# K and V tiles multiplied among the small level products of a chunked recurrence, with the forget gate's softplus moved

## The edit

PE now multiplies seven of the eight contraction steps of one tile among the level products: K's tile 0 among those of tile 0, K's tile 2 among tile 1's, V's tile 0 among tile 2's, V's tile 2 among tile 3's. One step stands after L, two after each of the first three heads' products. The eighth stays where the whole tile was. V's and Q's banks are swapped between 6 and 7. ACT's softplus of the forget gate moves from the item `ff` to the start of `("hgrn", 1)`, and DVE's operations that use it move from `ff` to after tile 2's attention.

```diff
@@ banks
-                grp(f"fv{item[1]}", 6 + item[1] % 2, "dve")
+                grp(f"fv{item[1]}", 6 + (item[1] + 1) % 2, "dve")
-                grp(f"fq{item[1]}{item[2]}", 6 + (item[2] + 1) % 2, "act")
+                grp(f"fq{item[1]}{item[2]}", 6 + item[2], "act")
@@ ScalarE
-                if item[0] == "ff":
+                if item == ("hgrn", 1):
                     taken(act, "ff")
                     alink(act, A.activation(ssel[0:8, 0:TOK], cf[0:8, 0:TOK], ACT.Abs))
...
@@ VectorE
                 read("dve", "lpT", V.tensor_copy(lf[0:8, SEQ:SEQ + PAST], bank[2][0:8, 0:PAST]))
+
+            def fox_logf():
                 dve.wait_ge(s_ln, HGH + 1)
...
                     if i + 1 < NTILE:
                         attention(i + 1)
+                    if i == 1:
+                        fox_logf()
                     if 0 < i + 2 < NTILE:
                         operands(i + 2)
@@ TensorE
-            def token_major(name, i, b):
+            def token_major(name, i, b, ks=range(KT)):
                 w = wslot(name, HW)
-                begin(f"{name}{i}")
-                for k in range(KT):
+                if ks[0] == 0:
+                    begin(f"{name}{i}")
+                for k in ks:
...
-                end(f"{name}{i}", ins)
+                if ks[-1] == KT - 1:
+                    end(f"{name}{i}", ins)
...
+            among = {0: ("fk", 0), 1: ("fk", 2), 2: ("fv", 0), 3: ("fv", 2)}
+
+            def project_among(i, ks):
+                if i in among:
+                    name, tile = among[i]
+                    if ks[0] == 0 and tile == 0:
+                        loaded(pe, name)
+                    token_major(name, tile, 6 + (tile + (name == "fv")) % 2, ks)
...
                     end(f"L{i}", ins)
+                project_among(i, range(0, 1))
                 for c, nm in enumerate(("Da", "Db")):
...
                         h = 2 * c + hh
+                        if h:
+                            project_among(i, range(2 * h - 1, 2 * h + 1))
...
-                    token_major("fk", item[1], 6 + item[1] % 2)
+                    token_major("fk", item[1], 6 + item[1] % 2, range(7 if item in among.values() else 0, KT))
...
-                    token_major("fv", item[1], 6 + item[1] % 2)
+                    token_major("fv", item[1], 6 + (item[1] + 1) % 2, range(7 if item in among.values() else 0, KT))
```

More of the change, by code:

```diff
@@ L1024, in _ @@
                     read("act", f"fq{h}{c}", A.copy(fqT[:, h, c * HALF:(c + 1) * HALF],
-                                                    bank[6 + (c + 1) % 2][:, 0:HALF]))
+                                                    bank[6 + c][:, 0:HALF]))
                 if item[0] == "hgrn":
@@ L1467, in _ @@
                     filled(dve, f"fv{i}")
-                    b = bank[6 + i % 2]
+                    b = bank[6 + (i + 1) % 2]
                     if i < 4:
@@ L1930, in _ @@
                 if item[0] == "fk":
-                    if item[1] == 0:
-                        loaded(pe, "fk")
-                    token_major("fk", item[1], 6 + item[1] % 2)
+                    token_major("fk", item[1], 6 + item[1] % 2, range(7 if item in among.values() else 0, KT))
                 elif item[0] == "fkT":
@@ L1948, in _ @@
                 elif item[0] == "fv":
-                    if item[1] == 0:
-                        loaded(pe, "fv")
-                    token_major("fv", item[1], 6 + item[1] % 2)
+                    token_major("fv", item[1], 6 + (item[1] + 1) % 2, range(7 if item in among.values() else 0, KT))
                 elif item[0] == "fq":
@@ L1954, in _ @@
                         loaded(pe, "fq")
-                    feature_block("fq", *item[1:], 6 + (item[2] + 1) % 2)
+                    feature_block("fq", *item[1:], 6 + item[2])
                 else:
```

## The computation

```python
h = rms_norm(x, gain) * (1.0 + scale_m) + shift_m
hq, hf, hi, hg, fq, fk, fv, ff = jnp.split(h @ w_in, IN_SPLITS, axis=-1)

def hgrn_chunk(S, q, k, v, logf):             # first mixer, 4 heads x (128x128) state
    b = jnp.cumsum(logf, axis=1)
    o_inter = jnp.einsum('blhk,bhkv->blhv', q * jnp.exp(b), S)
    decay = jnp.exp(jnp.where(causal, b[:, :, None] - b[:, None, :], -jnp.inf))
    att = jnp.einsum('bthk,bshk,btshk->bhts', q, k, decay)
    o_intra = jnp.einsum('bhts,bshv->bthv', att, v)
    S_new = jnp.exp(b[:, -1])[..., None] * S + jnp.einsum(
        'bshk,bshv->bhkv', k * jnp.exp(b[:, -1:] - b), v)
    return S_new, o_intra + o_inter

# second mixer, 8 heads x 64: softmax(q k^T / 8 + c_q - c_k) v
logf = jax.nn.log_sigmoid(ff + f_bias)        # the forget gate
c = jnp.cumsum(logf, axis=1)
```

## Baseline

| what | value |
|---|---|
| time, median of three runs | 743.01 us |
| the profiled execution's own time, and its span | 741.67 us, 739.9 us |
| busy in the span: PE, PE weight load, DVE, ACT, POOL | 672.9, 438.5, 371.5, 213.6, 207.6 us |
| mean granted TensorE clock | 0.976 of full speed |
| DMA share of 16 engines, and GB/s, from 500 to 600 us (experts) | 1.02, 415 GB/s |
| PE from 170 to 176 us (tile 0's level products) | 4.14 us busy |
| PE from 191 to 199 us (tile 1's) | 5.95 us busy |
| PE from 217 to 225 us (end of K's items) | 3.55 us busy |
| ACT, softplus of the forget gate (Abs, Exp, table load, Ln) | from 218.47 to 221.78 us |
| DVE, log forget values and their sums, L1396 to L1401 | 0.68, 0.18, 1.21, 0.74 and 0.56 us |
| DVE, operands of tile 1 begin; PE's last product of tile 0's Db ends | 179.45 us; 175.73 us |

### Its profile

The page is one execution under the profiler, slowest core; times in us unless marked ns, Lnnn a source line. Parts: engine busy times, 40 slices in busy tenths (PEclk is TensorE's granted clock), DMA queues, the critical chain, the costliest instruction groups (busy, mean ns, idle before and its releaser), DMA issues. The chain is left out here.

```text
span 739.9 us, 19337 instructions
## 1 busy us (share of the span) xinstructions
PE 672.9 (91%) x7575; PEld 438.5 (59%) x7575; DVE 371.5 (50%) x1051; ACT 213.6 (29%) x437; POOL 207.6 (28%) x339
## 2 busy tenths in 40 slices
PE   2999999998889999998899988799999999899981
PEld 0686457545546667665754447566676666676640
DVE  4210003439678732365665448545555555555555
ACT  4220006531435201266401120223232232232213
POOL 1121120184321210210100000344444444444431
PEclk9999999999998999999899998999999999999997
DMA  8983555703003323470096239799999999999754
GB/s 321 402 325 108 234 188 197 300 16 115 31 15 130 119 93 136 172 263 1 5 394 275 86 110 397 281 413 415 414 414 415 415 410 405 387 418 416 277 200 176
DMA packets 38418, 182.97 MB, mean 247 GB/s; under 512 B 5912, under 2 KB 6312, under 8 KB 22672
## 3 DMA queue, kind: packets, MB, share of 16 engines
q1 hardware_dynamic: 29968, 158.88, 54.4%
q0 software_dynamic: 8384, 23.12, 8.7%
HBM read 169.57 MB, written 15.28 MB: 250 GB/s over the span
## 5 line engine op out<-in xcount | busy, mean ns | idle before, releaser
L1829 PE MATMUL bank<-weights,x_hT 128*128 128x512 f32 x256 | 113.3, 601 | 0.0
L1813 PE MATMUL bank<-x_hT,weights 128*128 128x272 f32 x384 | 89.6, 394 | 0.0
L2138 PE MATMUL bank<-weights,R 128*32 128x256 f32 x1408 | 80.6, 380 | 6.6 <-issue 4.4
L1829 PEld LDWEIGHTS bank<-weights,x_hT 128*128 128x128 f32 x256 | 48.6, 192 | 60.3 <-issue 60.2
L1813 PEld LDWEIGHTS bank<-x_hT,weights 128*128 128x128 f32 x384 | 72.3, 190 | 16.9 <-issue 1.9
L865 POOL DMA_INDIRECT y_d<-R,x_hT x44 | 45.4, 1033 | 97.7 <-DVE R L1635 47.1
L2138 PEld LDWEIGHTS bank<-weights,R 128*32 128x32 f32 x1408 | 54.0, 110 | 30.5 <-issue 8.0
L1130 ACT ACTIVATE R<-bank 128x128 f32<-128x128 f32 x44 | 12.3, 279 | 173.9 <-PE bank L2138 173.9
L1130 ACT ACT_TABLE_LOAD x44 | 56.5, 1283 | 19.5 <-DVEq L1246 18.8
L859 POOL DMA_INDIRECT R<-h_d,x_hT x46 | 48.0, 1044 | 44.6 <-POOL x_hT L878 26.3
L2059 PE MATMUL bank<-weights,x_hT 128*128 128x512 f32 x128 | 57.9, 599 | 0.0
(11 more groups left out here) (365 smaller groups left out, 968.5 us busy)
## 6 DMA issues: line engine op xcount, KB each, us to landing
weights<-in_w_ada SPq DMA_DIRECT2D x24, 1024.0 KB, 11.2
weights<-in_w_exp_gate SPq DMA_DIRECT2D x16, 1024.0 KB, 11.4
weights<-in_w_exp_down SPq DMA_DIRECT2D x16, 1024.0 KB
weights<-in_w_exp_up SPq DMA_DIRECT2D x16, 1024.0 KB, 11.1
R<-in_w_exp_down SPq DMA_DIRECT2D x16, 1024.0 KB, 11.1
weights<-in_w_in SPq DMA_DIRECT2D x7, 2048.0 KB, 9.1
R<-in_w_exp_up SPq DMA_DIRECT2D x8, 1024.0 KB
R<-in_w_exp_gate SPq DMA_DIRECT2D x8, 1024.0 KB, 11.3
```

The costliest lines, as they stand in the source:

```text
L1813: ins = T.matmul(bank[b][:, 0:HALF], w[:, k, h * P:(h + 1) * P], hT[:, k, c * HALF:(c + 1) * HALF], start=(n == 0), stop=(n == KT - 1))
L1829: ins = T.matmul(bank[b][:, :], hT[:, k, i * P:(i + 1) * P], w[:, k, :], start=(k == 0), stop=(k == KT - 1))
L2138: ins = T.matmul(bank[2][32 * j:32 * j + 32, 0:2 * P].rearrange("p (w f) -> p w f", w=2), XT[:, k, :], W2[:, :, k, j * P:(j + 1) * P], sta ...
```

## Expected

The prediction took PE, nearly always busy, to set the pace. Later K turns, a returned clock loss and the bank 7 wait gave 3.4 - 1.4 + 5.6 = 7.6 us, about 8, for 751 us, between 744.5 and 757.

## Timing with the edit

New time over old: 1.0298, so slower.

The changed kernel takes 764.4 us, the median of four runs (763.16 to 767.98), against 742.89 us before: a ratio of 1.0298, 95% interval 1.0272 to 1.0323. It is slower by 21.5 us.

A forecast was written before the change was run, and what follows sets the result against it.

The forecast's parts named there:

- Slower by the chain from PE over DVE and ACT: Late Db delays DVE, then ACT's copies of K and the read of V's tile 0; slower by over 0.3%, chance 0.81.
- The three idle times: PE's waits before K's turns 0 and 2 and V's tile 2; the last two forecast at some 5 and 5.6 us.
- The delay of tile 0's Db, 4.3 us, and 3.2 us lost at K's first turn: Tile 0: Db ends 4.3 us later even without issue gaps; K's first turn moves from 191.2 to 194.4 us.
- The copy of tile 2 ends at 223.7 and K's last turn comes 3.4 us later: K's tile 2: copy ends at 223.7 us, PE idles some 5 us; K's last turn comes about 3.4 us later.
- tile 1's delay: In tile 1, the delay was claimed to grow to some 7.4 us, from 3.3 and 4.1.
- A clock that stays up would return 1.4 us: Half clock for about 5 us after PE's waits at the end of K; its absence would save 1.4 us.
- The softplus out of ACT's way: At the end of K, the moved softplus no longer stands in ACT's way, worth 3.3 us.
- The bank of V's tile 2: V's tile 2 needs bank 7, held until DVE reads V's tile 0 near 257 us; PE waits 5.6 us.

## Looking back

### Why the prediction was wrong in size and right in direction

**The main cause.** The change puts seven eighths of a tile, 6.15 us of wide matmuls, ahead of the last of the tiny level products (Db of a tile). DVE needs that last product before it can go on, ACT needs what DVE makes next (the end exponents) before it copies the tile of K that PE waits for to turn it, that is to transpose it, and DVE's read of V's tile 0 stands behind the same chain. So PE stood idle 6.45, 6.22 and 6.03 us where it had waited 0.34 us at most, and about 6.5 to 8 us more went to a halved clock behind these three waits. With ACT's copies of K put ahead of the exponentials that wait for DVE, the kernel took 751.57 us; with DVE's reads of V's tile 0 and of the turned log forget values put ahead of its next operands, 755.59; with both, 743.99, against 743.16 us for the kernel before beside it. PE's list was the changed one in all three.

**Slower by the chain from PE over DVE and ACT: right.** That K's copies, and then the read of V's tile 0, come late because DVE gets Db late was foretold. The three idle times were foretold nearly in size as well: 5.1 us by its own numbers (PE done at 191.2 - 1.86, turn at 194.4), some 5 and 5.6 us, measured 6.45, 6.22 and 6.03. The forecast of 751 us for a measured 764.4 failed in what it added to them.

**The delay of tile 0's Db, 4.3 us, and 3.2 us lost at K's first turn: too small.** DVE started on this Db at 181.63 us and at 175.84 before, 5.8 us later, and the turn came 4.7 us later. 0.55 us of this was there ahead of tile 0's first product (170.64 us and 170.09 before), in the part that the change leaves alone. Missing in the sum was what the alternation costs. Two steps of a tile and one head's products take 243.58 - 241.10 = 2.48 us, where two steps alone take 7.03 / 4 = 1.76 and one head's products alone 0.44 (172.63 - 172.19 us before): 0.28 us for each of four groups, 1.1 us a tile. The Trainium skill, "TensorEngine Tiling (Array Packing)", section "Key Properties", says that changing the tiling mode drains TensorE. The trace lists the wide matmuls as 128*128 and the tiny ones as 128*32 and agrees that a change has a price, here 0.28 us for a wide group and a tiny one together; that it is a drain, no run shows.

**"The copy of tile 2 ends at 223.7 and K's last turn comes 3.4 us later": the step that failed.** The copy of K's tile 2 ended at 228.83 us (228.26 + 0.57), turn 2 came at 229.46, 12.6 us later than before, and the last turn 11.6 us later. The forecast put tile 1's delay at 3.3 + 4.1 = 7.4 us, with tile 1's products and its piece of K at full clock, though its own numbers had PE idle 5.1 us ahead of them. DVE started on tile 1's Db at 210.40 us, 12.7 us later than at 197.67. The 5.3 us more are the clock, the first turn and the alternation. The clock was at 0.54 from 195 to 204 us; with this one wait filled with dummy matmuls it was 1.00, and the same work took 2.9 us less. The first turn was 1.4 us later than forecast (4.7 against 3.3), and tile 1's alternation costs 1.1 us. Between turn 2 and the last turn the forecast had the moved softplus take back 4 us of the delay (7.4 to 3.4). That stretch took 7.59 us before (224.44 - 216.85) and 6.55 in the changed kernel, partly at low clock, so only 1.0 us came back; with the waits filled it took 4.40 us (230.08 - 225.68), and 3.2 would have.

**"A clock that stays up would return 1.4 us": the wrong sign.** The low clock of the kernel before followed a wait, and the change was forecast to have more of them. With all three waits filled by dummy matmuls, as long and as useless as the waits, the kernel took 756.45 us, 8.0 us less than the changed kernel; the profiles give 6.5 us up to the first block of Q. The Trainium skill, "TensorE: Matmul & The Clock Gate", section "What's actually happening", says that "the default state is throttled, and activity releases the throttle". By that rule a new wait can be paid a second time, and the trace agrees: 0.54, 0.69 and 0.56 of full speed granted in the stretches behind the three.

**The softplus out of ACT's way: right, small.** Moved alone, it took the 3.50 us wait away and the kernel to 740.68 us, 2.3 us faster. With it put back in the changed kernel the time was 762.38 us, no longer than with it moved, because what ACT gains by the move is lost on DVE: its 3.4 us of log forget values then stand between tile 2's Db and the read of V's tile 0, which takes 18.5 us from there and not 15.1. The forecast had them there.

**The bank of V's tile 2.** The forecast laid the third wait to bank 7, at 5.6 us, and 6.03 were measured; PE and the read both came some 10 us later than forecast (257 and 267.22 us for the read), so their distance stayed. That names the wait but not the whole cause: with V's tile 2 multiplied whole, PE waited 4.5 us at bank 3 for the very next read in DVE's list, and the kernel took 762.09 us. Only moving DVE's reads took the wait away.

**The sum.** At the first block of Q the changed kernel is 21.1 us behind. PE waited 8.7 us before (4.8 for ACT, 3.9 of issue gaps) and 19.9 after: 11.2 us more. The low clock adds some 4.8 us, an estimate: 6.5 behind the three waits and 1.5 behind the one of 1.30 us, less what the kernel before lost to it, 1.4 us behind its wait of 3.50 us and 1.8 behind its first issue gap (two tiles of K took 15.70 us there, 13.90 at full clock). The alternation is 4 x 1.1 = 4.4 by the spacing above, and 0.55 us was there from the start. That makes 21.0 us. Each share of the clock is uncertain, since it changes from execution to execution: behind the first issue gap 0.66 was granted from 175 to 180 us before, and 1.00 from 174 to 181 us with the softplus moved alone. That the alternation costs 4.4 us in the end was read from spacings only, not run. In the kernel with both new orders it about cancels the 3.9 us of issue gaps that the pieces hide, which would explain why that kernel only equals the one before. The profile of the changed kernel had a further 1.68 us in Q's last blocks (12.95 us, 11.27 in most other profiles) at a clock of 0.73 from 320 to 325 us, which is why its span grew by 22.8.

### What to carry to other kernels

Before putting work in front of a product, ask who waits for that product, and follow each engine's list in order to the next thing that TensorE itself needs from it: a read that is one item behind the late one is late too. If the filler must go there, first move the reads that TensorE waits for ahead of the work that hangs on the late product. And reckon a long idle time of TensorE twice, once as itself and once as low clock behind it; here 6.5 to 8 us stood behind three waits of 6 us each.

### What the runs showed of the hardware

- The two issue gaps, 1.86 and 2.06 us, fell into runs of tiny matmuls that PE took in at about 48 instructions per 0.44 us. With wide matmuls between them they were gone, in every kernel with the pieces in tiles 0 and 1, and present (1.84 and 2.21 us) with the softplus moved alone. What they are, no run shows.
- A wide group of two steps (1.76 us) and one head's tiny products (0.44 us) after each other took 2.48 us, 0.28 us more than the two apart.
- Dummy matmuls of 128x128 hold the clock at 1.00 through a wait of 6 us; put behind the wait, the same 28 of them took 9.09 and not 6.41 us.
- A low clock needs no long wait: in one execution half clock followed the issue gap of 1.86 us (0.50 from 176 to 178 us), though not the one of 2.06 us (1.00 from 197 to 204 us).
